# Latent attention: rotary columns laid out twice in the weights, key columns of two heads in one product

**Trace summary.** The page is one execution under the profiler, slowest core; times in us unless marked ns, Lnnn a source line. Parts: engine busy times, 40 slices in busy tenths (PEclk is TensorE's granted clock), DMA queues, the critical chain, the costliest instruction groups (busy, mean ns, idle before and its releaser), DMA issues.

```text
span 3292.4 us, 64468 instructions
## 1 busy us (share of the span) xinstructions
PE 3166.4 (96%) x27118; PEld 3083.2 (94%) x27118; DVE 2487.2 (76%) x3822; ACT 1775.3 (54%) x2723; POOL 3.0 (0%) x6
## 2 busy tenths in 40 slices
PE   6989999999999999989999999999999999988999
PEld 6889999998999999889999989999979999987999
DVE  8988899987887766877676677667666667678766
ACT  4556555565564545665454546454455455457544
POOL 0000000000000000000000000000000000000000
PEclk9999999999999999999999999999999999999999
DMA  7456578444656455426556535555534555543453
GB/s 290 137 180 236 182 273 311 153 128 155 244 177 233 163 190 186 148 91 208 188 184 188 190 129 174 189 179 193 188 120 158 191 174 197 187 160 104 166 190 129
DMA packets 164353, 597.94 MB, mean 182 GB/s; under 512 B 18240, under 2 KB 18272, under 8 KB 163936
## 3 DMA queue, kind: packets, MB, share of 16 engines
q1 hardware_dynamic: 164064, 593.81, 53.1%
HBM read 592.69 MB, written 1.05 MB: 180 GB/s over the span
## 4 chain that ended last, share of the span: by engine, by line
PE 74%; DVE 17%; ACT 6%; issue 2%; DMA 1%; SPq 0%; DVEq 0%; ACTq 0%
PE ps L512 23%; PE ps L513 23%; PE ps L514 23%; DVE wlo L472 6%; DVE fa L1819 2%; ACT whi L460 2%; ACT h L2015 1%; DVE fa L2713 0%; PE ps L519 0%; DMA land<-w_ada 0%; DMA land<-w_in 0%; DVE land L678 0%; PE ps L525 0%; PE ps L520 0%; PE ps L1399 0%
## 5 line engine op out<-in xcount | busy, mean ns | idle before, releaser
L512 PE MATMUL ps<-h,whi 128*128 128x256 f32 (+1 forms) x5136 | 1448.2, 282 | 10.5 <-DVE wlo L472 8.2
L514 PE MATMUL ps<-h,wlo 128*128 128x256 f32 x5184 | 1452.5, 280 | 0.0
L513 PE MATMUL ps<-h,whi 128*128 128x256 f32 (+1 forms) x5136 | 1439.2, 280 | 0.0
L472 DVE TENSOR_TENSOR wlo<-land,whi 128x1024 fp32r<-128x1024 f32 (+2 forms) x1026 | 1210.7, 1216 | 239.6 <-ACT whi L460 238.3
L460 ACT ACTIVATE whi<-land 128x1024 fp32r<-128x1024 f32 (+2 forms) x1026 | 1022.5, 1044 | 145.9 <-PE ps L514 125.9
L512 PEld LDWEIGHTS ps<-h,whi 128*128 128x128 f32 (+1 forms) x5136 | 971.3, 189 | 14.5 <-DVE wlo L472 10.6
L514 PEld LDWEIGHTS ps<-h,wlo 128*128 128x128 f32 x5184 | 979.7, 189 | 0.0
L513 PEld LDWEIGHTS ps<-h,whi 128*128 128x128 f32 (+1 forms) x5136 | 971.2, 189 | 0.8
L512 PE MATMUL ps<-y,whi 128*128 128x256 f32 x1472 | 410.9, 279 | 0.0
L513 PE MATMUL ps<-y,whi 128*128 128x256 f32 x1472 | 410.9, 279 | 0.0
L514 PE MATMUL ps<-y,wlo 128*128 128x256 f32 x1472 | 410.9, 279 | 0.0
(11 more groups left out here) (482 smaller groups left out, 3255.3 us busy)
## 6 DMA issues: line engine op xcount, KB each, us to landing
land<-w_gu SPq DMA_DIRECT2D x352, 512.0 KB, 3.5
land<-w_dn SPq DMA_DIRECT2D x176, 512.0 KB, 3.5
land<-w_in SPq DMA_DIRECT2D x136, 512.0 KB, 3.6
land<-w_ada SPq DMA_DIRECT2D x96, 512.0 KB, 4.5
land<-w_up SPq DMA_DIRECT2D x88, 512.0 KB, 4.1
land<-hg_in SPq DMA_DIRECT2D x64, 512.0 KB, 3.4
land<-w_down SPq DMA_DIRECT2D x44, 512.0 KB, 4.3
land<-ple_gate SPq DMA_DIRECT2D x32, 512.0 KB, 3.6
```

Source lines behind the costliest of these rows:

```text
L472: dve.tensor_tensor(w.lo, g.slot(n), w.hi.bitcast(F32), ALU.subtract).then_inc(*D_("w_lo", n))
L512: pe.matmul(out, w.hi, x.hi, start=first, stop=False, skip_group_check=skip)
L513: pe.matmul(out, w.hi, x.lo, start=False, stop=False, skip_group_check=skip)
L514: return pe.matmul(out, w.lo, x.hi, start=False, stop=last, skip_group_check=skip)
```

**Timings so far.**

| | us |
|---|---|
| median of 3 runs | 3292.95 |
| the runs | 3291.28 to 3294.01 |
| span of the profiled execution | 3292.4 |
| busy: TensorE, VectorE, ScalarE | 3166.4, 2487.2, 1775.3 |
| mean granted TensorE clock | 0.983 |

**Task.**

```
q = (rmsnorm(mla_cq, g_cq) @ w_uq).reshape(b, s, 8, 64 + 32)
q_nope, q_rope = split(q, [64]);  q = concat([q_nope, apply_rope(q_rope, cos, sin)])
kv = (rmsnorm(mla_ckv, g_ckv) @ w_ukv).reshape(b, s, 8, 64 + 64)
k_nope, v = split(kv, [64])
k = concat([k_nope, broadcast(apply_rope(mla_kr, cos, sin))])      # one rotated key for all heads
yb = softmax_attention(q, k, v) @ mla_w_o
apply_rope(t): t1, t2 = halves of t;  [t1 * cos - t2 * sin, t2 * cos + t1 * sin]
```

**Patch.** The weights are laid out anew on the way in. A `uq` tile has for each head its 96 columns and then the 32 rotary columns once more with their halves swapped (`turned`), so the product itself gives the turned columns in rows 96 to 127; the minus sign goes into the table of sines. The product with the constant matrix goes. VectorE's rotation reads both parts from the `uq` bank itself, which is now held until it has read it; ScalarE copies only the 64 plain rows. The one key gets the same (`w_kr`, 128 columns). In a `ukv` tile the key columns of four heads stand together ahead of their value columns, so one product gives the keys of two heads; there are two `ukv` steps of two products where there were four. In the written order `rope:0` comes shortly after `uq:0`, and `uq:3` comes ahead of the last two query rotations; in layer 1 `merge2:3` now stands behind `rope:2`.

```
+def turned(a):
+
+    return _span(a + 16, 16) + _span(a, 16)
+
+
 WIN = plan_win()
+UQ = [[n for a in (192 * j, 192 * j + 96) for n in _span(a, 96) + turned(a + 64)] for j in range(4)]
+UKV = [[n for part in (0, 64) for h in range(4) for n in _span(512 * j + 128 * h + part, 64)] for j in range(2)]
 CF0, DA0, SCU0, SCB0, MLA0, GATE0 = 0, 4, 10, 14, 16, 18
...
-    mla_square:1 da_turn:3 sc_conv:0 da_values:1 sc_conv:1 ya_square:0 uq:0 scb:0 sc_conv:2 mla_norm:1 sc_conv:3
-    conv:18 da_values:2 scb:1 gate2:0 gate2:1 da_values:3 wo2:0 wo2:1 mla_apply:1 merge2:0 ya_square:1 merge2:1
-    gate2:2 ya_norm:0 gate2:3 wo2:2 wo2:3 ya_apply:0 merge2:2 merge2:3 uq:1 uq:2 ya_norm:1 rope:0 rope:1 ya_apply:1
-    rope:2 uq:3 rope:3 rope:4 kr_all:0 ukv:0 ukv:1 ukv:2 ukv:3 conv:19 mv:0 mla_scores:0 mla_scale:0 mv:1 mla_scores:1
...
+    mla_square:1 da_turn:3 sc_conv:0 da_values:1 sc_conv:1 ya_square:0 uq:0 scb:0 sc_conv:2 rope:0 mla_norm:1
+    sc_conv:3 conv:18 da_values:2 scb:1 gate2:0 gate2:1 da_values:3 wo2:0 wo2:1 mla_apply:1 merge2:0 ya_square:1
+    merge2:1 gate2:2 ya_norm:0 gate2:3 wo2:2 wo2:3 ya_apply:0 merge2:2 merge2:3 uq:1 uq:2 ya_norm:1 rope:1 uq:3 rope:2
+    ya_apply:1 rope:3 rope:4 kr_all:0 ukv:0 ukv:1 conv:19 mv:0 mla_scores:0 mla_scale:0 mv:1 mla_scores:1 cf_sum:0
...
-    da_turn:3 conv:16 da_values:1 sc_conv:0 sc_conv:1 scb:0 da_values:2 sc_conv:2 uq:0 ya_square:0 sc_conv:3 scb:1
-    gate2:1 mla_apply:1 da_values:3 conv:17 wo2:0 ya_square:1 wo2:1 ya_norm:0 merge2:0 merge2:1 conv:18 gate2:2
-    gate2:3 wo2:2 ya_apply:0 merge2:2 wo2:3 uq:1 uq:2 ya_norm:1 merge2:3 rope:0 ya_apply:1 rope:1 rope:2 uq:3 rope:3
-    rope:4 kr_all:0 conv:19 cf_sum:0 ukv:0 ukv:1 ukv:2 ukv:3 mv:0 mv:1 mla_scores:0 mla_scale:0 mla_scores:1 cf_mean:0
...
+    da_turn:3 conv:16 da_values:1 sc_conv:0 sc_conv:1 scb:0 da_values:2 sc_conv:2 uq:0 rope:0 ya_square:0 sc_conv:3
+    scb:1 gate2:1 mla_apply:1 da_values:3 conv:17 wo2:0 ya_square:1 wo2:1 ya_norm:0 merge2:0 merge2:1 conv:18 gate2:2
+    gate2:3 wo2:2 ya_apply:0 merge2:2 wo2:3 uq:1 uq:2 ya_norm:1 rope:1 uq:3 rope:2 merge2:3 ya_apply:1 rope:3 rope:4
+    kr_all:0 conv:19 cf_sum:0 ukv:0 ukv:1 mv:0 mv:1 mla_scores:0 mla_scale:0 mla_scores:1 cf_mean:0 gate1:0
...
 def qkv_ready(kind):
-    return {"a": [("qk", 3)], "b": [("roped", 3), ("kr_all",), ("mk", 3)]}[kind]
+    return {"a": [("qk", 3)], "b": [("mq", 3), ("roped", 3), ("kr_all",), ("mk", 1)]}[kind]
...
             n = take_tensor(g, pe, "w_kr", lay)
-            group(g, pe, n, 8, 96, 0, ps[0:96, T:2 * T], g.h, m=96).then_inc(*D_("tile", n))
+            group(g, pe, n, 8, 128, 0, ps[:, T:2 * T], g.h).then_inc(*D_("tile", n))
         elif step == "mla_norm":
...
             pe.wait_ge(*W("c", st, 2))
-            pe.wait_ge(*W(*g.banks.use(bank, "mq", st, i)))
+            pe.wait_ge(*W(*g.banks.use(bank, "rot_sin", st, i)))
             for c in range(2):
-                mm = group(g, pe, n, 3, 192, c * 96, ps[0:96, c * T:(c + 1) * T], M.c, m=96)
+                mm = group(g, pe, n, 3, 256, c * 128, ps[:, c * T:(c + 1) * T], M.c)
             mm.then_inc(*D_("tile", n))
-        elif step == "rope":
-            src = M.mq[0:96, 2 * i * T:(2 * i + 2) * T] if i < 4 else M.krb[0:96, 0:T]
-            pe.wait_ge(*(W("mq", st, i) if i < 4 else W("kr", st)))
-            pe.wait_ge(*W(*g.banks.use(3 + i % 2, "rot_sin", st, i)))
-            for c in range(2 if i < 4 else 1):
-                mm = pe.matmul(g.ps[3 + i % 2][0:96, c * T:(c + 1) * T], g.C("rot", 0, 96, 0, 96), xk(src, c), start=True,
-                               stop=True)
-            mm.then_inc(*D_("rot", st, i))
         elif step == "ukv":
...
                 pe.wait_ge(*W("c", st, 4))
-            if i % 2 == 0:
-                held.append(take_tensor(g, pe, "mla_w_ukv", 2 * lay + i // 2))
+            held.append(take_tensor(g, pe, "mla_w_ukv", 2 * lay + i))
             pe.wait_ge(*W(*g.banks.use(bank, "mk", st, i)))
             for c in range(2):
-                mm = group(g, pe, held[i // 2], 2, 512, (i % 2 * 2 + c) * 128, ps[:, c * T:(c + 1) * T], M.c[:, 3 * T:5 * T])
+                mm = group(g, pe, held[i], 2, 512, c * 128, ps[:, c * T:(c + 1) * T], M.c[:, 3 * T:5 * T])
             mm.then_inc(*D_("ukv", st, i))
...
                     a = (3 + k) * T + i * 128
-                    heads = Pair(*[v[:, k * 512:(k + 1) * 512].rearrange("p (h c) -> p h c", h=4)[:, :, 64:128]
-                                   for v in (w.hi, w.lo)])
-                    mm = mm3(pe, ps[:, h * T:(h + 1) * T].rearrange("p (h c) -> p h c", h=4), M.c[:, a:a + 128],
-                                    heads, k == 0, k == 1)
+                    mm = mm3(pe, ps[:, h * T:(h + 1) * T], M.c[:, a:a + 128], w[:, k * 512 + 256:k * 512 + 512], k == 0, k == 1)
                 if i:
...
             act.wait_ge(*W("angle", i))
-            act.activation(g.trig[64:96, i * T:(i + 1) * T], g.t(5)[64:96, T:2 * T], ACT.Sin).then_inc(*D_("trig", i))
+            act.activation(g.trig[64:96, i * T:(i + 1) * T], g.t(5)[64:96, T:2 * T], ACT.Sin,
+                           scale=g.C("sign", 0, 1, 64, 96) if i else 1.0).then_inc(*D_("trig", i))
         elif step == "mla":
...
             act.activation(M.cc[:, 1024:1280], ps[:, 0:T], ACT.Copy).then_inc(*D_("cc", st, 2))
-            act.activation(M.krb[0:96, :], ps[0:96, T:2 * T], ACT.Copy).then_inc(*D_("kr", st))
+            act.activation(M.krb[64:96, :], ps[64:96, T:2 * T], ACT.Copy)
+            act.activation(M.krs[64:96, :], ps[96:128, T:2 * T], ACT.Copy).then_inc(*D_("kr", st))
         elif step == "mla_square":
...
                     act.wait_ge(*W("gated", st, 0, i + 2))
+                else:
+                    act.wait_ge(*W("roped", st, i + 2))
             act.activation(dst, ps[:, :], ACT.Tanh, scale=0.5).then_inc(*D_("gate", st, b, i))
...
             act.wait_ge(*W("scores", st, "a", 3, 1))
-            act.activation(M.mq[0:96, 2 * i * T:(2 * i + 2) * T], ps[0:96, :], ACT.Copy).then_inc(*D_("mq", st, i))
+            act.activation(M.mq[0:64, 2 * i * T:(2 * i + 2) * T], ps[0:64, :], ACT.Copy).then_inc(*D_("mq", st, i))
         elif step == "ukv":
-            if i % 2 == 0:
-                held = take_scalar(g, act, "mla_w_ukv", 2 * lay + i // 2)
+            held = take_scalar(g, act, "mla_w_ukv", 2 * lay + i)
             if i == 0:
...
             act.wait_ge(*W("ukv", st, i))
-            act.activation(M.mk[0:64, 2 * i * T:(2 * i + 2) * T], ps[0:64, :], ACT.Copy).then_inc(*D_("mk", st, i))
+            k = M.mk[0:64, 4 * i * T:(4 * i + 4) * T].rearrange("p (c h t) -> p c h t", c=2, h=2)
+            act.activation(k[:, :, 0, :], v2(ps[0:64, :]), ACT.Copy)
+            act.activation(k[:, :, 1, :], v2(ps[64:128, :]), ACT.Copy).then_inc(*D_("mk", st, i))
         elif step == "mv":
...
-def rope_vector(g, dve, st, i, d):
+def rope_vector(g, dve, st, i, tile, ps, d):
+
     D_, W, S_, L_ = g.m.done, g.m.when, g.m.step, g.m.last
-    n = d.shape[1] // T
     cos, sin = g.trig[64:96, 0:T], g.trig[64:96, T:2 * T]
-    o = g.t(2 + i % 2)[64:96, 0:n * T]
-    dve.wait_ge(*W("rot", st, i))
+    o = g.t(i % 2)[64:96, :]
+    dve.wait_ge(*W("tile", tile))
     dve.wait_ge(*W("trig", 1))
-    if n == 1:
-        dve.tensor_tensor(o, g.ps[3 + i % 2][64:96, 0:T], sin, ALU.mult).then_inc(*D_("rot_sin", st, i))
-        dve.tensor_tensor(d, d, cos, ALU.mult).then_inc(*S_("vector_step"))
-    else:
-        dve.tensor_tensor(v2(o), v2(g.ps[3 + i % 2][64:96, :]), bc2(sin), ALU.mult).then_inc(*D_("rot_sin", st, i))
-        dve.tensor_tensor(v2(d), v2(d), bc2(cos), ALU.mult).then_inc(*S_("vector_step"))
+    dve.wait_ge(*W("scores", st, "a", 3, 1))
+    dve.tensor_tensor(v2(d), v2(ps[64:96, :]), bc2(cos), ALU.mult).then_inc(*S_("vector_step"))
+    dve.wait_ge(*W("mq", st, i))
+    if i >= 2:
+        dve.wait_ge(*W("roped", st, i - 2))
+    dve.tensor_tensor(v2(o), v2(ps[96:128, :]), bc2(sin), ALU.mult).then_inc(*D_("rot_sin", st, i))
     dve.wait_ge(*W("rot_sin", st, i))
+    dve.tensor_tensor(d, d, o, ALU.add).then_inc(*D_("roped", st, i))
+
+
+def key_rope_vector(g, dve, st, d, s):
+
+    D_, W, S_, L_ = g.m.done, g.m.when, g.m.step, g.m.last
+    cos, sin = g.trig[64:96, 0:T], g.trig[64:96, T:2 * T]
+    dve.wait_ge(*W("kr", st))
+    dve.wait_ge(*W("trig", 1))
+    dve.tensor_tensor(d, d, cos, ALU.mult)
+    dve.tensor_tensor(s, s, sin, ALU.mult).then_inc(*S_("vector_step"))
     dve.wait_ge(*L_("vector_step"))
-    dve.tensor_tensor(d, d, o, ALU.add).then_inc(*D_("roped", st, i))
+    dve.tensor_tensor(d, d, s, ALU.add).then_inc(*D_("roped", st, 4))
...
         elif step == "uq":
-            take_vector(g, dve, "mla_w_uq", 4 * lay + i)
+            held["uq", i] = take_vector(g, dve, "mla_w_uq", 4 * lay + i), ps
         elif step == "rope":
             if i < 4:
-                dve.wait_ge(*W("mq", st, i))
-                rope_vector(g, dve, st, i, M.mq[64:96, 2 * i * T:(2 * i + 2) * T])
```

(14 more changed lines are left out.)

**Effect.** New time over old: 1.0027, so close to no change.

| | kernel before | changed kernel |
|---|---|---|
| median of 8 runs, us | 3292.99 | 3301.30 |
| the runs, us | 3289.77 to 3295.76 | 3297.61 to 3304.95 |
| span of the profiled execution, us | 3292.4 | 3300.6 |

The ratio is 1.0027, 95% interval 1.0018 to 1.0037. The spans differ by 8.2 us, the medians by 8.3, so the two profiled executions can stand for the difference.

What follows compares the result with a forecast made beforehand. VectorE's queue up to kr_all sets when TensorE's scores start in layer 0. Layer 0 +6.1, layer 1 -0.8 and bank waits +0.25 gave +5.55 us, forecast 3298.5 us, range 3290 to 3303.

Steps and rivals of the forecast that it cites:

- third rival: Slower beyond the forecast: layer 1 also restarts at 1.2 GHz, or layer 0 loses 3.4 us; 3301 to 3303 us, chance 0.17.
- TensorE's lost work is hidden: Both layers: rotation products and 24 key matmuls a layer go, 14.2 us in all, nearly all where TensorE waits anyway.
- Wider uq products cost nothing: TensorE, uq steps: 128 result rows for 96 cost 0; longer loads would add 3.7 us if loads set the pace.
- Wider splits, 0.8: Layer 0, uq tiles of 768 columns for 576: +0.6 us in VectorE's queue and 0.2 on ScalarE ahead.
- rope:0 early, +2.0 at the variance: Layer 0: the rotation moved behind sc_conv:2 on VectorE makes ya_norm:0's variance 2.0 us late.
- Wait ahead of uq:2, 4.4; sums end at 218.0; VectorE waits 1.75: Layer 0: TensorE's longer wait lowers its clock, ya_norm:1's sums run slowly, and VectorE waits 1.75 us for them.
- New wait for ScalarE's half, 1.55: Layer 0: with uq:3 moved forward, VectorE's split stands 1.55 us for ScalarE's half of the same tile.
- `kr_all` at 236.05: Layer 0: the copy of the rotated key to all heads ends 4.1 us later, at 236.05 for 231.97.
- Scores 3.1 us behind it: Layer 0: scores follow kr_all after 3.1 us, not 3.6, as no key product stands ahead of the values product.
- Slow restart at layer 0's scores, 2.5: Layer 0: TensorE starts the scores at 1.2 GHz after working in pieces; 1.9 to 3.4 us lost, 2.5 taken.
- Layer 1: -0.8: Layer 1: early rope:0 free, kr_all 1.1 us later, then 3.1 us to the scores for 5.0; net 0.8 saved.
- The rest, +0.25: Both layers: bank waits that become just late add 0.25 us to the sum.

Runs made afterwards that it cites:

- e2: The copied variant: changed kernel's weight layouts, but the order of the kernel before, ScalarE copying all 128 query rows and VectorE rotating from SBUF; 3300.60 us, ratio 1.0024.
- e4: Kernel before with only the shared key products added, rotation by matmul kept; 3294.23 us, ratio 1.0005.
- g1: Kernel before plus three dependent VectorE instructions of a rotation's size behind sc_conv:2 in layer 0, result unread; 3295.35 us, ratio 1.0012.
- e1: Changed kernel with uq:3 put back late in both layers and merge2:3 back ahead of layer 1's rotations, rope:0 still early; 3298.35 us, ratio 1.0020.
- e3: As e2, but with rope:0 early as in the changed kernel; 3297.61 us, ratio 1.0024.
- g2: e1's kernel plus idle products (matmuls nothing reads) in TensorE's waits in both layers; 3291.66 us, ratio 0.9996.
- g3: e4's kernel plus six idle products (matmuls nothing reads) ahead of layer 0's first scores only; 3290.37 us, ratio 0.9997.
- f4: Kernel before plus idle products (matmuls nothing reads) in its two longest TensorE waits, ahead of rope:3 in both layers; 3297.76 us, ratio 1.0021.

**Why the prediction was right, and where its sizes were off.**

The forecast was 3298.5, the range 3290 to 3303; the median is 3301.3. The range held, and the mechanisms named were there. But the likeliest case (3296.5 to 3300.5) ended 0.8 us below the result, and "within 0.2%" was given more than "slower": what came was what the third rival said, a slow restart in layer 1 too. There was some luck in it: the two layers by themselves cost 9.9 us for 5.3, which would have been 3302.9, just inside the range, and the 1.7 us that came back elsewhere are not the change's doing. Of the signs named, the variance, the wait ahead of `uq:2`, VectorE's new waits and the clock came; `kr_all` was 5.2 us later in layer 0, not 3 to 4.

- *TensorE's lost work is hidden.* Right: 14.2 us fewer, and none of it in the time. What the text did not say is that this work also kept the clock up; it priced a slow restart in layer 0, but as a term of its own. e2 and e4 show it: with the products gone the wait ahead of layer 0's scores is 3.5 to 9.4 us, and each restart there costs 1.5 to 2.3.
- *Wider uq products cost nothing.* Right. TensorE's stretch with `uq:0` and `uq:1` ends at 208.05 in the changed kernel and 208.07 before, and its 96-wide products took eleven to the microsecond as its 128-wide did. The loads were longer by less than their columns: 188 ns for 162, at 128 for 96. The Trainium skill ("Perfetto Trace Analysis", "Identifying the Most-Contended Engine") judges TensorE's headroom by its FLOPs and by the busy share of its loads. The estimate that the forecast drew from it, 3.7 us if loads set the pace, is not borne out in that stretch.
- *Wider splits, 0.8.* In the copied variant 0.64 on the same way.
- *rope:0 early, +2.0 at the variance.* Measured +2.97 in the changed kernel, +2.4 in g1. A rotation takes 2.17 us (168.45 to 170.6) for 2.0. Another 0.6 stood there ahead of it; 0.16 of that is `uq:0`'s wider split, which lies earlier, and the rest is no more than chance: among kernels with the old order in that place the variance starts between 194.6 and 195.8.
- *Wait ahead of uq:2, 4.4; sums end at 218.0; VectorE waits 1.75.* Measured 5.24, 219.2 and 2.04.
- *New wait for ScalarE's half, 1.55.* Measured 1.42, and in e1 0.26 is left.
- *`kr_all` at 236.05.* (231.97 + 4.1 is 236.07.) Measured 237.18: a mis-sized sum, 1.1 short, nearly all of it in the term of rope:0 (2.97 for 2.0).
- *Scores 3.1 us behind it.* Measured 3.65. The term was mis-sized, mostly in the four key copies, which end 3.4 us behind `kr_all` for 3.0: they take 0.59 us each, one behind the other, where two took 1.07 (they now write heads that don't lie side by side; that this is why was not tested). The saved product gives nothing here.
- *Slow restart at layer 0's scores, 2.5.* Measured 2.52 (17.02 - 14.50). Layer 0: 7.8 for 6.1.
- *Layer 1: -0.8.* Here the step failed. The early rotation was called free there. It is not: TensorE stands idle 0.83 us at `wo2:0`, whose input VectorE wrote at 734.72 to 735.15, just before, and loses 1.07 on the kernel before (the row names no releaser; the times fit). e1 and e3, which keep rope:0 early, lose 1.0 and 0.8 at the same place, e2 and e4 nothing. `kr_all` is 1.5 late (1.1 forecast). Behind it 1.4 us are saved (1.9 forecast). The restart at 1.2 GHz, left out of the sum with a chance of 0.4, costs 0.9 (8.73 us from the first to the third score product, for 7.80). Sum +2.1.
- *The rest, +0.25.* Measured -1.7, by the length of slow stretches in places that the change doesn't touch. What decides whether such a stretch lasts 7 or 14 us stays open; nothing tried here controls it.

Adding up: 7.8 + 2.1 - 1.7 = 8.2 for 5.55. Undoing the two causes found, with the change itself kept (g2), gives a time not told from that of before.

**What to carry to other kernels.**

Work taken off an engine that waits anyway is not free to take if that work kept its clock up: ask what the engine does in the microseconds before the next stretch that everything waits for. A fall of the clock beside another engine's queue cost nothing that shows here (g3); fill the wait just ahead of the work that sets the end, and leave the harmless one empty. And a step that is moved earlier is paid where it lands: three small instructions of 2.1 us on a queue without room cost 3.4 there (g1).

**What was not expected of the hardware.**

Idle products in a wait can lengthen a kernel: f4, by 7 us.

Three VectorE instructions of a rotation take 2.01 us in the kernel before, 2.17 in the changed one and 2.22 in e2. The second instruction of the first rotation, before and changed:

```profile
214.82 0.67 DVE L1774 TENSOR_TENSOR fa<-fa,trig 32x512 f32<-32x512 f32 x1
```

```profile
169.17 0.70 DVE L1773 TENSOR_TENSOR tmps<-ps,trig 32x512 f32<-32x512 f32 x1
```

Before, it starts 0.62 us behind the first, 0.07 before that one's end (214.20 and 0.69); in the changed kernel it starts 0.72 behind (168.45 and 0.69), after the end, and so it does in e2 (216.55, 217.27). In none of the three does it wait for the first by a semaphore. What differs is that before both read rows 64 to 95, while in the other two one reads rows 64 to 95 and the other rows 96 to 127. The two products of the key's rotation in e2, which both read rows 64 to 95, start 0.33 us apart at 0.41 us each. That the rows decide it was not tested by itself.

The same work of TensorE behind the same wait was at 1.2 GHz for 7 us in one execution and 14 in another, with TensorE busy from the end of the wait on.
